# A four-layer hybrid decoder step: the engines' loops written out as straight code

**Profile.** One profiled execution on the slowest core, in us unless ns is written; L12 is line 12 of the kernel. 1 busy time (PEld: TensorE's weight loads), 2 busy tenths in 40 slices (PEclk: granted clock), 3 DMA queues, 4 the chain that ended last, 5 costly groups with the idle time before them and its releaser, 6 DMA issues.

```text
span 3335.8 us, 55717 instructions
## 1 busy us (share of the span) xinstructions
PE 3162.0 (95%) x19786; PEld 2810.1 (84%) x19786; DVE 1334.4 (40%) x3416; ACT 1193.9 (36%) x2501; POOL 559.3 (17%) x432
## 2 busy tenths in 40 slices
PE   6999999999998999999989899989899999999999
PEld 5979798897997888888869799979797969789799
DVE  3241413226344443444445766653423141422631
ACT  3232323223234555455543555532323231322421
POOL 1112021110211111011101122322111202111021
PEclk8999999999999999999989999999999999999999
DMA  6748485675423444444452122231143332424642
GB/s 180 241 155 251 142 239 188 196 246 192 130 64 114 141 138 140 141 142 140 144 189 84 34 62 61 61 123 49 42 155 95 125 125 64 151 74 154 202 134 82
DMA packets 529257, 449.66 MB, mean 135 GB/s; under 512 B 24802, under 2 KB 464098, under 8 KB 529058
## 3 DMA queue, kind: packets, MB, share of 16 engines
q1 hardware_dynamic: 422978, 325.24, 31.5%
q10 hardware_dynamic: 106080, 121.74, 10.6%
HBM read 348.05 MB, written 165.97 MB: 154 GB/s over the span
## 4 chain that ended last, share of the span: by engine, by line
PE 68%; issue 14%; DVE 10%; ACT 3%; POOL 3%; DMA 1%; SPq 0%; POOLq 0%; ACTq 0%; DVEq 0%
PE psum L295 17%; PE psum L296 16%; PE psum L297 16%; POOL Wl L251 3%; PE psum L934 2%; PE psum L930 2%; PE psum L1341 2%; PE psum L1368 2%; DVE Hl L335 2%; DVE hraw L379 2%; PE psum L926 1%; DVE hraw L429 1%; PE psum L1357 1%; PE psum L909 1%; PE psum L1411 1%
## 5 line engine op out<-in xcount | busy, mean ns | idle before, releaser
L295 PE MATMUL psum<-Hh,Wh 128*128 128x384 f32 (+1 forms) x4896 | 1638.0, 335 | 105.5 <-DVE Hl L335 30.9
L296 PE MATMUL psum<-Hl,Wh 128*128 128x384 f32 (+1 forms) x4896 | 1578.0, 322 | 0.0
L297 PE MATMUL psum<-Hh,Wl 128*128 128x384 f32 (+1 forms) x4896 | 1577.0, 322 | 0.0
L295 PEld LDWEIGHTS psum<-Hh,Wh 128*128 128x128 f32 x4896 | 933.7, 191 | 160.9 <-issue 65.1
L251 POOL TENSOR_TENSOR Wl<-wraw,Wh 128x512 fp32r<-128x512 f32 (+1 forms) x416 | 530.6, 1297 | 2582.3 <-ACT Wh L242 2581.2
L296 PEld LDWEIGHTS psum<-Hl,Wh 128*128 128x128 f32 x4896 | 935.2, 191 | 6.1 <-issue 0.3
L297 PEld LDWEIGHTS psum<-Hh,Wl 128*128 128x128 f32 x4896 | 932.5, 190 | 0.0
L242 ACT ACTIVATE Wh<-wraw 128x512 fp32r<-128x512 f32 (+1 forms) x416 | 235.1, 615 | 292.8 <-PE psum L297 153.4
L437 DVE TENSOR_TENSOR xT<-psum,xT 128x384 f32<-128x384 f32 x168 | 86.3, 513 | 295.1 <-PE psum L297 294.3
L328 ACT ACTIVATE Hh<-hraw 128x384 fp32r<-128x384 f32 (+1 forms) x252 | 116.5, 489 | 146.1 <-DVE hraw L429 74.2
L989 ACT ACTIVATE hraw<-psum 128x384 f32<-128x384 f32 (+1 forms) x96 | 43.9, 457 | 315.8 <-PE psum L297 315.8
(11 more groups left out here) (200 smaller groups left out, 2819.3 us busy)
## 6 DMA issues: line engine op xcount, KB each, us to landing
wraw<-in_ret_w_in SPq DMA_DIRECT2D x96, 512.0 KB, 4.4
scratch_kc<-in_cache_kt SPq DMA_DIRECT2D x64, 512.0 KB, 6.4
scratch_vc<-in_cache_vt SPq DMA_DIRECT2D x64, 512.0 KB, 6.7
arena<-in_state_ret ACTq DMA_DIRECT2D x64, 512.0 KB, 6.4
out_ret_state_sample<-arena ACTq DMA_DIRECT2D x64, 512.0 KB, 4.7
arena<-scratch_kc SPq DMA_DIRECT2D x64, 512.0 KB, 4.1
arena<-scratch_vc SPq DMA_DIRECT2D x64, 512.0 KB, 4.2
scratch_on<-arena ACTq DMA_DIRECT2D x78, 256.0 KB, 2.4
```

What stands on the lines that cost most here:

```text
L295: nc.tensor.matmul(out, hi, xh, start=(k == 0), stop=False)
L296: nc.tensor.matmul(out, hi, xl, start=False, stop=False)
L297: last = nc.tensor.matmul(out, lo, xh, start=False, stop=(k == kt - 1))
```

**Timings so far.**

- time, median of 3 runs: 3334.89 us (3330.94 to 3338.69)
- span of the profiled execution: 3335.8 us
- instructions executed: 55717
- TensorE matmuls, busy: 3162.0 us (95%)
- TensorE weight loads, busy: 2810.1 us (84%), beside the matmuls
- VectorE, ScalarE, GpSimd, busy: 40%, 36%, 17%
- mean granted TensorE clock: 0.981
- chain that ended last: TensorE 68%, issue 14%, VectorE 10%
- instruction transfers: 2.10 MB and 0.58 MB in two queues

**Reference program.**

```python
def reference(x_prompt, x_sample, state_ret, cache_k, cache_v, page_table, ...):
    xp, xs = x_prompt, x_sample
    for i in range(4):
        kind, j = i % 3, i // 3
        hp, hs = rms_norm(xp, norm_g[i]), rms_norm(xs, norm_g[i])
        if kind == 0:    # 4 heads, key width 256, value width 512, chunks of 128 positions
            op, Sp = retention_branch(hp, zeros, ret_w_in[j], ret_w_out[j])
            os_, Ss = retention_branch(hs, state_ret[j], ret_w_in[j], ret_w_out[j])
        elif kind == 1:  # 8 heads with two keys of width 64, value width 128, paged cache of 1024 positions
            q, k, v, g = diff_project(hp, diff_w_in[j], ...)
            op = diff_output(diff_attend_prompt(q, k, v, lam), g, ...)
            q, k, v, g = diff_project(hs, diff_w_in[j], ...)
            os_ = diff_output(diff_attend_sample(q, k, v, cache_k, cache_v, j, page_table, lam), g, ...)
        else:            # width 1536 in 12 blocks of 128: convolution, two gates, a linear scan
            op, hpl, cpl = rg_lru_branch(hp, h0, c0, *lru_args)
            os_, hsl, csl = rg_lru_branch(hs, state_lru_h[j], state_lru_conv[j], *lru_args)
        xp, xs = xp + op, xs + os_
    return xp, xs, the retention states, the new key and value rows, the LRU states
```

**Change tried.** Every `Fori` of the five instruction streams becomes a Python loop that writes its body out once for each value, in both retention layers, the attention layer and the LRU layer. So the streams hold no branch and no loop register any more; `Pos` and the chain of VectorE's own counts yield constants, and slices by the loop's register become fixed addresses. The helpers that carried the chain's count through a loop go away. The order of the work in each stream and all buffers stay as they are.

```diff
@@ -90,22 +90,12 @@
     def __init__(self, eng, sem):
-        self.eng, self.sem, self.n, self.off = eng, sem, 0, 0
+        self.eng, self.sem, self.n = eng, sem, 0
...
         ins.then_inc(self.sem, 1)
-        self.eng.wait_ge(self.sem, self.n + self.off)
-
-    def loop(self, i, start, per):
-
-        self.at, self.per = self.n, per
-        self.off = (i - start) * per
-
-    def done(self, rounds):
-        assert self.n - self.at == self.per, (self.n - self.at, self.per)
-        self.n = self.at + self.per * rounds
-        self.off = 0
+        self.eng.wait_ge(self.sem, self.n)
@@ -596,7 +586,6 @@
         RTR = 26
-        RCH = 8 * 11 + 11
         SUP_AT = {21: (0, 1), 22: (2, 3), 28: (4,), 29: (5,), 30: (6,), 31: (7,)}
@@ -666,14 +655,9 @@
             sp.dma_start(rsel, A["c_sel"][:, P + 8:P + 16]).then_inc(r_sel, 16)
-            if lay == 0:
-                for h in range(RH - 1):
-                    head(h)
-                    weights(h + 1, (0, 1))
-            else:
-                with sp.Fori(0, RH - 1) as h:
-                    head(h)
-                    weights(h + 1, (0, 1))
+            for h in range(RH - 1):
+                head(h)
+                weights(h + 1, (0, 1))
             head(RH - 1)
@@ -965,7 +949,7 @@
             head(0, True)
-            with pe.Fori(1, RH) as h:
+            for h in range(1, RH):
                 head(h, False)
@@ -1049,15 +1033,14 @@
             head(0, True)
-            with act.Fori(1, RH) as h:
+            for h in range(1, RH):
                 head(h, False)
...
             ch.link(nc.vector.memset(qz, 0.0))
-            with dve.Fori(0, RH) as h:
+            for h in range(RH):
                 unit, raw, n1, n8, ntr = ret_places(lay, h)
                 n2 = Pos(2 * RH * (lay // 3), h, 2)
-                ch.loop(h, 0, RCH)
                 for s in range(36):
@@ -1120,7 +1103,6 @@
                           .then_inc(r_fo, 1)
-            ch.done(RH)
@@ -1128,7 +1110,7 @@
             head(0, range(1, RU_IN))
-            with pool.Fori(1, RH) as h:
+            for h in range(1, RH):
                 head(h, range(RU_IN))
@@ -1201,30 +1183,26 @@
-            def __init__(self, i, proj, attn, dyn):
+            def __init__(self, i, proj, attn):
                 self.i, self.proj, self.attn = i, proj, attn
...
                 def pos(base, per):
-                    return Pos(base, i, per) if dyn else Pos(base + per * i)
+                    return Pos(base + per * i)
                 self.unit = pos(UNIT_AT[1], 4)
...
-        def diff_rounds(eng, body, ch=None, then=None):
-            body(Round(0, True, False, False))
+        def diff_rounds(body, then=None):
+            body(Round(0, True, False))
             if then is not None:
                 then()
-            with eng.Fori(1, DH) as i:
-                if ch is not None:
-                    ch.loop(i, 1, DCH_PER)
-                body(Round(i, True, True, True))
-            if ch is not None:
-                ch.done(DH - 1)
-            body(Round(DH, False, True, False))
+            for i in range(1, DH):
+                body(Round(i, True, True))
+            body(Round(DH, False, True))
@@ -1284,11 +1262,11 @@
             sp.wait_ge(page_cp, 16 * 2 * NS * PAGES)
-            body(Round(0, True, False, False))
-            with sp.Fori(1, DH - 1) as i:
-                body(Round(i, True, True, True))
-            body(Round(DH - 1, True, True, False), True)
-            body(Round(DH, False, True, False))
+            body(Round(0, True, False))
+            for i in range(1, DH - 1):
+                body(Round(i, True, True))
+            body(Round(DH - 1, True, True), True)
+            body(Round(DH, False, True))
             out_sp(sp, 1, wout, UNIT_AT[1] + 32, RAW_AT[1] + 32, [(4, 0)], diff_stage_wait, loaded=2,
@@ -1488,7 +1466,7 @@
-            diff_rounds(pe, body)
+            diff_rounds(body)
             out_pe(pe, 1, UNIT_AT[1] + 32, [(4, 0)], LAST == 1)
@@ -1637,10 +1615,8 @@
-            diff_rounds(act, body, then=lam)
+            diff_rounds(body, then=lam)
             out_act(act, 1, UNIT_AT[1] + 32, RAW_AT[1] + 32, [(4, 0)], LAST == 1, beside={8: lru_setup_act})
-
-        DCH_PER = 27
@@ -1768,7 +1744,7 @@
-            diff_rounds(dve, body, ch, then=lam)
+            diff_rounds(body, then=lam)
             out_dve(dve, ch, 1, UNIT_AT[1] + 32, [(4, 0)], LAST == 1, 0.5, beside={8: lru_setup_dve})
@@ -1777,7 +1753,7 @@
             head(0, range(1, 4))
-            with pool.Fori(1, DH) as h:
+            for h in range(1, DH):
                 head(h, range(4))
@@ -1851,7 +1827,7 @@
-            with sp.Fori(0, LRU_B // 2 - 1) as i:
+            for i in range(0, LRU_B // 2 - 1):
                 block_pair(i * 2, True)
@@ -1884,7 +1860,7 @@
             block(1, 1, 0)
-            with pe.Fori(1, LRU_B // 2) as i:
+            for i in range(1, LRU_B // 2):
                 block(i * 2, 0, i)
@@ -1941,7 +1917,7 @@
             block(0, True)
-            with act.Fori(1, LRU_B - 1) as n:
+            for n in range(1, LRU_B - 1):
                 block(n)
@@ -1953,8 +1929,6 @@
             out_act(act, 2, LU + LRU_IN, LU + LRU_IN, [(6, 0), (7, KT)], LAST == 2, beside={5: tail, 8: states}, begun=True)
-
-        LCH_PER = 9
@@ -2042,10 +2016,8 @@
-            with dve.Fori(0, LRU_B - 1) as n:
-                ch.loop(n, 0, LCH_PER)
+            for n in range(0, LRU_B - 1):
                 block(n)
-            ch.done(LRU_B - 1)
             clear_sums(dve, ch, 2)
@@ -2067,7 +2039,7 @@
             block(0, (1,))
-            with pool.Fori(1, LRU_B - 1) as n:
+            for n in range(1, LRU_B - 1):
                 block(n, (0, 1))
```

**Effect.** Faster: a run takes 1.1% less time than it did.

The kernel with all loops written out takes 3300.01 us (3297.09 to 3303.12, 4 runs) against 3334.94 us on the same chip: 0.9888 of the time before, 95% interval 0.9870 to 0.9906. By the ratio that is 37 us less (3334.89 x 0.0112), between 31 and 43 us.

A forecast was written before the change was run, and what follows sets the result against it. TensorE, busy 95% of the span, was taken to bound the kernel nearly everywhere. Retention jumps 23 us plus LRU blocks 2 us gave 25 us less, to 3310 us, between 3300 and 3325.

The forecast's parts named there:

- The retention jumps: Jumps between heads in layers 0 and 3 cost TensorE 7.75 and 15.30 us; counted in full, 23 us.
- The attention wait: TensorE's 2.29 us idle per attention round, nearly all one mid-round wait for VectorE's reduction of sample scores, stays.
- The attention jump: In the attention layer, the jump back at the end of a round costs almost nothing.
- The LRU blocks: An LRU block leaves TensorE idle 0.37 us, paced by VectorE; at most 3.7 us over ten, counted as 2.
- The feared side: Straight attention and LRU code stalls on fetches in 17 rounds and blocks: about 48 us, near 3358 us; slower 0.05.

**Why the prediction was right in direction and too small.**

**The main cause.** Two loops carry nearly all of the 37 us that were gained (0.9888 of the time before). The larger part is TensorE's jump back to the start of a retention head, a body that is too long to be kept: with that loop alone written out, the way from the first to the last head took 567 us in either retention layer instead of 574 and 583. The smaller part is SyncE's attention loop: written out alone it took the seven attention rounds from 614.4 to 604.5 us, since its transfers were issued sooner and a store landed earlier. Both together gave 3304.14 us against 3336.78 us (ratio 0.9903).

**The retention jumps: right, and slightly too small.** The prediction read the cost of a jump as the excess of a head that holds one over the first head, which runs straight into the loop, and counted 7.75 + 15.30 = 23 us. Measured: 8.4 + 17.1 = 25.5 us, of which 23.5 us lie in the four stretches that hold a jump. The other 2.0 us come from the parts of the heads without one, which took 66.4 us instead of up to 67.0; the prediction counted nothing there. The traces show what the sum is made of. In layer 3 before, TensorE's last matmul ahead of a jump starts at 2749.16 us and the next at 2754.91 us, and then the clock is low (columns: length, TensorE busy, the other engines, granted clock, DMA, GB/s):

```profile
2749.45:2754.91 5.46, 0.00 (x1) 0.01 (x1) 0.00 (x0) 1.54 (x3) 2.48 (x2) 0.78 0.47 124
2754.91:2759.43 4.52, 4.52 (x14) 4.52 (x15) 0.00 (x0) 0.00 (x0) 0.00 (x0) 0.52 0.41 120
2759.43:2764.00 4.57, 4.57 (x28) 4.57 (x28) 0.00 (x0) 0.49 (x1) 0.00 (x0) 1.00 0.00 0
```

The jump leaves TensorE idle for 5.46 us, and in the next 4.5 us it does 14 matmuls at a clock of 0.52, nearly all at the lower level of 1.2 GHz, where the following 4.6 us hold 28 at full clock: some 2.2 us more, 7.7 in all; this jump's excess was 7.65 us. The profile puts that wait down to GpSimd's split (the wait ends 0.2 us after it), but with only TensorE's loop written out it is gone, and GpSimd still loops there. Reading the excess from head to head, and not from the idle time alone, was right: it took the lowered clock in.

**The attention wait would stay: the step that failed.** The prediction saw 2.29 us of idle TensorE in an attention round, found it to be one wait for a reduction by VectorE, and took that for work of the round that no loop touches, so it counted 0. The wait is in truth the end of a longer chain: TensorE waits for VectorE, which had waited for a ScalarE evacuation, which waits until the store of the gate has landed and its buffer is free. The store competes with four key loads and a weight load of 512 KB each that SyncE issues at that time. In the second round SyncE took 3.14 us from the first of these issues to the last in the loop and 2.25 us in straight code; there the store's buffer was free 0.98 us sooner and TensorE's wait 0.97 us shorter. With SyncE's loop alone written out TensorE's mid-round wait fell from 13.2 to 6.4 us over seven rounds, and the rounds that had a lowered clock after it (two of seven before) disappeared. The seven rounds became 9.9 us shorter: TensorE's idle time fell by 6.8 us, and its busy time, which the lowered clock had stretched, by 3.1 us. In the kernel with all loops written out the rounds became 8.4 us shorter, since one of them still met a long wait (2.39 us) and the lowered clock. With ScalarE's attention loop alone written out the rounds gained only 1.6 us. How the loads hold up the store is read from the traces; their order was not varied by itself. So the prediction's sum lacked 8.4 us for the attention rounds and 2.5 us for the retention heads; 3.0 us more of the 38.9 us between the two traces are scatter as far as these runs tell.

**The attention jump costs almost nothing: right.** A round, some 1440 instructions of TensorE with its waits and its register arithmetic, was fetched once and kept: 5 packets in its instruction queue over seven rounds. With two rounds in one body of its loop, TensorE was idle for 2.85 and 3.51 us at its two jumps, the queue fetched 42 packets, and the rounds took 10.3 us longer. The Trainium skill (page "Runtime: NRT & Kernel Launch", section "Instruction fetch mechanics") says that TensorE's instruction memory holds 2048 instructions and is refilled in blocks of 16 KB. It also says there that a taken branch to a target outside the current window of two pages must wait for a fetch. The traces agree with the 2048 and the blocks: the packets are 2.10 MB / 128 = 16 KB, a round of some 1440 instructions was kept, and a head of some 2320 and two rounds of some 2880 were not. A window of two blocks would not have held the round, which was kept all the same: at the section's 256 instructions to a block the round fills, as an estimate, more than five. Where between 1440 and 2320 the limit lies no run here shows.

**The LRU blocks: right in size, in part by luck.** The prediction chose 2 us out of at most 3.7 us, and the eleven blocks gave 2.0 us, from the two traces only. In the kernels that keep the LRU loops they took 297.1 to 297.3 us, against 295.1 us, so the gain is no scatter; which of the loops gives it wasn't tried.

**The feared side, straight code that starves an engine: it didn't come.** The fetched bytes rose from 2.68 to 3.27 MB, and over the attention rounds TensorE shows no new wait; the straight passages of the retention heads have no idle time beside 252 GB/s of other traffic.

**What to carry to other kernels.**

Write out a loop first on the engine that bounds the kernel, and where its body is long: compare the iteration that runs straight into the loop with the ones behind a jump, and look for instruction packets inside the loop. Then look at the stream that issues transfers. With the loop register in its addresses and counts SyncE issued a load every 0.66 us here, and every 0.47 us without; that matters where a burst of loads shares the transfers with a store that somebody waits for. A wait that ends on an engine's arithmetic need not be that engine's time: follow it back until something busy or a transfer stands there, before counting it as fixed.

**What the runs showed of the hardware.**

- The cost of TensorE's jump over a body that isn't kept differs widely at the same code. In the kernel before, TensorE is idle for 3.34 and 2.32 us in layer 0 and for 5.46 and 5.22 us in layer 3, though layer 0 moves about twice the bytes. In the two kernels with only SyncE's or only ScalarE's attention loop written out, the jumps of layer 3 cost 5.1 to 5.7 us again; in the kernel whose attention loop of TensorE had two rounds in its body, they cost 1.99 and 1.97 us. Only there did TensorE's code ahead of the loop change. Why is open.
- SyncE issues four 512 KB loads in 2.31 us with a loop register in their addresses and in the counts waited for, and in 1.74 us with constants; from one issue to the next that is 0.66 against 0.47 us.
- A store of the gate issued into a burst of 2.5 MB of loads by another queue frees its buffer 5.8 to 7.4 us later in the kernel before and in the one with SyncE's attention loop alone written out. In one round with all loops written out, SyncE took 3.59 us for the four issues, the store was issued ahead of the last key load and the weight load, and ScalarE went on 4.8 us after it: of the attention rounds this one had the least idle time of TensorE, 0.24 us. So it is the bytes issued ahead of the store that seem to hold it up, and not a slow issue as such; one round is all there is for it.
